# Expert stage of a decoder-trunk layer: fixed units of 128 rows, shared units of 4 experts x 32 rows, floating units from rank 160

**Profile.** The page is one execution under the profiler, slowest core; times in us unless marked ns, Lnnn a source line. Parts: engine busy times, 40 slices in busy tenths (PEclk is TensorE's granted clock), DMA queues, the critical chain, the costliest instruction groups (busy, mean ns, idle before and its releaser), DMA issues.

```text
span 1771.3 us, 31442 instructions; the slowest of 8 cores (1752.8 to 1771.3 us)
## 1 busy us (share of the span) xinstructions
PE 1030.6 (58%) x9847; PEld 673.1 (38%) x9921; DVE 831.7 (47%) x1920; ACT 746.1 (42%) x1565; POOL 561.8 (32%) x587
## 2 busy tenths in 40 slices
PE   0145266877777777777867286750756567676000
PEld 0123045655556555655546154440322223333000
DVE  1214556565656575756643165655112112122687
ACT  1131065656565656655554053320322224354333
POOL 3133232322232232323221134434211113242687
PEclk9955579898888998988877598865888888899555
DMA  8913399765656665665590452203799999943565
GB/s 149 234 24 95 97 110 115 98 84 71 75 70 78 75 86 69 83 81 63 63 39 3 105 208 71 69 32 104 231 326 331 330 332 316 324 171 140 209 220 171
DMA packets 98512, 245.89 MB, mean 139 GB/s; under 512 B 38591, under 2 KB 47848, under 8 KB 91024
## 3 DMA queue, kind: packets, MB, share of 16 engines
q0 software_dynamic: 51360, 112.66, 38.3%
q1 hardware_dynamic: 46992, 131.22, 24.2%
HBM read 283.66 MB, written 104.16 MB: 219 GB/s over the span
## 4 chain that ended last, share of the span: by engine, by line
PE 29%; DMA 22%; DVE 17%; issue 14%; ACT 10%; POOL 4%; DVEq 1%; another core or an unknown queue 1%; POOLq 1%; ACTq 1%; SPq 0%; PEldq 0%
DMA y_buf<-ys 11%; DMA mix_all<-w_pack,idxw 4%; DVE cb L1500 3%; PE pf L2524 3%; PE pb L1045 3%; PE pf L2138 2%; DMA rb<-y_buf,y_row 2%; PE pf L1158 2%; PE pf L1172 2%; POOL tbl L2375 1%; DMA w_st<-w_in 1%; PE pf L1165 1%; DMA w_out_bf<-w_out 1%; PE pf L1111 1%; PE pf L1253 1%
## 5 line engine op out<-in xcount | busy, mean ns | idle before, releaser
L1500 DVE SCALAR_TENSOR_TENSOR cb<-gT,cw,cb 128x256 f32<-128x256 f32 x288 | 168.1, 587 | 72.2 <-ACT cb L1313 50.7
L2524 PE MATMUL pf<-wb_early,xTu 128*128 128x512 bf16 x312 | 90.5, 442 | 48.1 <-DMA wb_early<-w_pack 32.0
L2627 DVE TENSOR_TENSOR hh<-pf,sg 128x256 bf16<-128x256 f32 x64 | 27.2, 425 | 187.8 <-ACT sg L2560 134.6
L1045 PE MATMUL pb<-xT,w_in_bf 128*128 128x256 bf16 x768 | 106.6, 286 | 8.2 <-issue 5.3
L2138 PE MATMUL pf<-w_out_bf,mixT 128*128 128x512 bf16 (+1 forms) x258 | 72.8, 435 | 66.1 <-ACT mv L2177 27.7
L2634 DVE COPY ys<-pf 128x512 f32<-128x512 f32 x64 | 44.0, 688 | 124.5 <-DMA y_buf<-ys 117.1
L2566 ACT COPY ys<-pf 128x512 f32<-128x512 f32 x64 | 37.5, 586 | 144.8 <-DMA y_buf<-ys 136.9
L1045 PEld LDWEIGHTS pb<-xT,w_in_bf 128*128 128x128 bf16 x768 | 71.8, 102 | 29.5 <-issue 18.2
L2542 ACT COPY xTu<-pb 128x1024 bf16<-128x1024 bf16 x64 | 65.2, 1021 | 38.9 <-PE pb L2488 38.5
L1158 PE MATMUL pf<-PT 64*64 64x64 f32 x1024 | 49.5, 240 | 53.0 <-ACT PT L1407 44.2
L2672 POOL DMA_INDIRECT xg<-x1h,ufix x32 | 32.2, 1008 | 142.6 <-PE pb L2488 138.6
(11 more groups left out here) (536 smaller groups left out, 2956.1 us busy)
## 6 DMA issues: line engine op xcount, KB each, us to landing
y_buf<-ys SPq DMA_DIRECT2D x64, 512.0 KB
wb_early<-w_pack SPq DMA_DIRECT2D x20, 1536.0 KB, 24.3
mix_all<-w_pack SPq DMA_DIRECT2D x12, 1536.0 KB, 23.5
w_pack<-w_gate POOLq DMA_DIRECT2D x32, 512.0 KB, 19.4
w_pack<-w_up POOLq DMA_DIRECT2D x32, 512.0 KB, 24.5
w_pack<-w_down POOLq DMA_DIRECT2D x32, 512.0 KB, 26.9
w_st<-w_in SPq DMA_DIRECT2D x8, 1412.0 KB, 13.7
xf<-x_p SPq DMA_DIRECT2D x16, 512.0 KB, 4.2
```

Of the source, the lines that this page charges most:

```text
L1045: ins = t.matmul(W[c % 2][:, 0:ST], lhsT=k.w_in_bf[:, kc, 768 + c * 128:768 + (c + 1) * 128], rhs=xT[m % 2][:, kc, :], start=kc == 0, stop ...
L1500: v.scalar_tensor_tensor(out=cb[:, c, :], in0=gT[:, c, j:j + ST], scalar=k.cw[:, j, c:c + 1], in1=cb[:, c, :], op0=ALU.mult, op1=ALU.add). ...
L2524: ins = t.matmul(gu[u % 2][:], lhsT=xT[u % 2][:, kc, :], rhs=W[:, :, kc, :], start=kc == 0, stop=kc == 7)
```

**Old kernel.**

| | before |
|---|---|
| time, median of 3 runs | 1790.05 us (1783.15 to 1798.74) |
| span of the profiled execution, slowest core | 1771.3 us |
| spans of the 8 cores | 1752.8 to 1771.3 us |
| busy in the span: PE, DVE, ACT, POOL | 1030.6, 831.7, 746.1, 561.8 us |
| bytes moved by the DMA queues of this core | 245.89 MB |
| expert stage in the trace | about 1221 us to 1628 us |

**Task.**

```python
def hier_moe(x, w_router_group, w_router_expert, w_gate, w_up, w_down):
...
    g_top_p, g_top = lax.top_k(g_prob, 1)
...
    e_top_p, e_top = lax.top_k(jax.nn.softmax(e_sel, axis=-1), TOP_K)
    e_top_p = e_top_p / jnp.sum(e_top_p, -1, keepdims=True)
    expert_id = g_top * EXPERTS_PER_GROUP + e_top
    gates = g_top_p * e_top_p
    combine = jnp.sum(jax.nn.one_hot(expert_id, N_EXPERTS, dtype=jnp.float32) * gates[..., None], axis=1)
    h = jax.nn.silu(jnp.einsum('nd,edf->nef', xt, w_gate)) * jnp.einsum('nd,edf->nef', xt, w_up)
    h = h * combine.astype(h.dtype)[..., None]
    y = jnp.einsum('nef,efd->nd', h, w_down)
```

**Change tried.**

- The table gets 18 rows of 128 for each expert in place of 17, and its ranks start at an offset of 96 (`PAD`), so that rank 161 begins a row.
- The units are now 72: 32 fixed ones ("F", ranks 1 to 128 of an expert), 8 shared ones ("Q", ranks 129 to 160 of four experts, 32 rows each), and 32 floating ones ("f", ranks above 160). A shared unit writes partitions 32j to 32j+31 of its PSUM tile with a matmul of its own for each expert j: 32 matmuls of 512 columns for gate and up in place of 8, 16 for down in place of 4.
- The order is no longer all fixed ones first: after every fourth fixed unit comes its shared one, and from expert 8 on a floating unit follows each fixed one. Four floating units (numbers 0 to 3, which are filled first) stay at the end.
- Six weight buffers serve the fixed and shared units (three of them lie in `mix_all`, which grows by one row block) and all six are filled during `proj`. The later loads are issued from ScalarE, four at a time, after a shared unit has ended. Floating units use a seventh buffer, and buffers 2 and 3 at the end.
- Index columns of fixed and shared units are clamped to the last token instead of skipping empty slots, so the zero fills of the row buffers go. The lists of floating units are computed between units 0 to 3 instead of ahead of the first unit. There are four output buffers in place of three.

```diff
@@ -2390,8 +2392,11 @@
             if s == 3:
                 s_.wait_ge(*k.w_cast.all())
             if 3 <= s < 6:
-                s_.dma_start(out=k.wb_early[s - 3][:], in_=k.w_pack[(s - 3) * 128:(s - 2) * 128, :]).then_inc(
-                    *k.w_early[s - 3].did())
+                s_.dma_start(out=k.wb[s - 3], in_=k.w_pack[(s - 3) * 128:(s - 2) * 128, :]).then_inc(*k.w_in[s - 3].did())
+            if s in (6, 12, NT + 1):
+                e = {6: 3, 12: 4, NT + 1: 5}[s]
+                s_.wait_ge(*pe_o.at(f"mt{min(s - 1, NT)}"))
+                s_.dma_start(out=k.wb[e], in_=k.w_pack[e * 128:(e + 1) * 128, :]).then_inc(*k.w_in[e].did())
...
-NB = 5
+NB = 6
 NX = 6
-NY = 3
-UNITS = [("F", e) for e in range(32)] + [("f", j) for j in range(32)]
+NY = 4
+TAIL = 4
+
+
+def unit_order():
+
+    units = []
+    back = list(range(31, TAIL - 1, -1))
+    for e in range(NE):
+        units.append(("F", e))
+        if e >= 8:
+            units.append(("f", back.pop(0)))
+        if e % 4 == 3:
+            units.append(("Q", e // 4))
+            if 3 <= e // 4 <= 6:
+                units.append(("f", back.pop(0)))
+    return units + [("f", j) for j in range(TAIL)]
...
+    def pe_up(t, u):
+        kind, q = UNITS[u]
+        if kind != "Q":
+            t.wait_ge(*w_landed(u))
+        t.wait_ge(*act_u.at(f"x{u}"))
+        if u >= 2:
+            t.wait_ge(*dve_u.at(f"g{u - 2}"))
+        for kc in range(8):
+            if kind == "Q":
+                for j in range(4):
+                    r = slice(j * REST, (j + 1) * REST)
+                    ins = t.matmul(gu[u % 2][r, :], lhsT=xT[u % 2][:, kc, r], rhs=up(wb[(4 * q + j) % NB])[:, :, kc, :],
+                                   start=kc == 0, stop=kc == 7)
+            else:
+                ins = t.matmul(gu[u % 2][:], lhsT=xT[u % 2][:, kc, :], rhs=up(wb[buf(u)])[:, :, kc, :], start=kc == 0,
+                               stop=kc == 7)
+        ins.then_inc(*pe_u.did(f"g{u}"))
...
     def pe(t):
...
-        t.wait_ge(*dve_i.at("t2"))
-        t.transpose(out=k.f[5][0:NE, 128:256], in_=tr[:], identity=k.idf[:]).then_inc(*pe_i.did("tr"))
         pe_rows(t, 0)
         for s in range(NU + 1):
-            if s == 2:
+            if s == 5:
+                t.wait_ge(*dve_i.at("t2"))
+                t.transpose(out=k.f[5][0:NE, 128:256], in_=tr[:], identity=k.idf[:]).then_inc(*pe_i.did("tr"))
+            if s == 7:
                 t.wait_ge(*dve_i.at("tlf"))
...
+    def w_load(a, e):
+        a.wait_ge(*pe_u.at(f"y1{AT['Q', (e - NB) // 4]}"))
+        a.dma_start(out=wb[e % NB], in_=k.w_pack[e * 128:(e + 1) * 128, :]).then_inc(*k.w_in[e % NB].did())
...
+            if s >= 2 and UNITS[s - 2][0] == "Q":
+                q = UNITS[s - 2][1]
+                for e in range(4 * q + NB, min(4 * q + NB + 4, NE)):
+                    w_load(a, e)
...
         v.wait_ge(*pe_i.at("cnt"))
-        v.tensor_copy(out=ufix[:], in_=k.f[5][:, 0:NE]).then_inc(*dve_i.did("ufix"))
+        v.tensor_scalar(out=ufix[:], in0=k.f[5][:, 0:NE], scalar1=float(NTOK - 1), scalar2=None, op0=ALU.min).then_inc(
+            *dve_i.did("ufix"))
+        v.tensor_scalar(out=uquad[:], in0=k.f[5][:, 96:104], scalar1=float(NTOK - 1), scalar2=None, op0=ALU.min).then_inc(
+            *dve_i.did("uquad"))
...
-        p.iota(thr_i[:], pattern=[[128, 16]], base=128, channel_multiplier=0).then_inc(*iot.did("thr"))
+        p.iota(thr_i[:], pattern=[[128, 16]], base=FIX + REST, channel_multiplier=0).then_inc(*iot.did("thr"))
...
-        for i in range(NX):
-            p.memset(xg[i][:], 0.0).then_inc(*xz.did("z"))
-        p.wait_ge(*xz.own())
         for u in range(NX):
             x_gather(p, u)
+        p.memset(w_flt[:], 0.0).then_inc(*wz.did("z"))
```

More of the change, by code:

```diff
@@ L33 @@
 LQ = -0.5 * math.log(128.0)
+FIX = 128
+REST = 32
+PAD = 96
+TROW = 18
+EMPTY = 4095
+NU = 72
 class Steps:
@@ L141, in tensors @@
     k.x1h = k.nc.dram_tensor("x1h", [NTOK, D], BF16, kind="Internal").ap()
-    k.tbl = k.nc.dram_tensor("tbl", [NE * 17 * 128, 1], I32, kind="Internal").ap()
+    k.tbl = k.nc.dram_tensor("tbl", [NE * TROW * 128, 1], I32, kind="Internal").ap()
     k.w_pack = k.nc.dram_tensor("w_pack", [NE * 128, 6144], BF16, kind="Internal").ap()
-    k.y_buf = k.nc.dram_tensor("y_buf", [64 * 128, D], F32, kind="Internal").ap()
+    k.y_buf = k.nc.dram_tensor("y_buf", [NU * 128, D], F32, kind="Internal").ap()
 def consts_alloc(k, sb):
@@ L173, in consts @@
     kk = sb("kk", [128, NT + 1, 8])
-    none = sb("none", [128, 544], I32)
+    none = sb("none", [128, TROW * NE], I32)
     const_in = Landed(k, "const_in")
@@ L293, in sample_attention @@
     scs = sb("scs", [NS * 3, 1536])
-    ncsT = sb("ncsT", [NS * 3, 1536])
+    ncsT = scs
     ext = sb("ext", [128, 12, NS, 7])
@@ L2299, in route_b @@
         v.wait_ge(*dve_p.own())
-        v.tensor_scalar(out=posi[:n, :, lo:hi], in0=pos[:n, :, lo:hi], scalar1=-1.0, scalar2=None, op0=ALU.add).then_inc(
+        v.tensor_scalar(out=posi[:n, :, lo:hi], in0=pos[:n, :, lo:hi], scalar1=float(PAD - 1), scalar2=None, op0=ALU.add).then_inc(
             *dve_p.did("pi"))
@@ L2407, in proj, with y_place @@
     sp(k.nc.sync)
-NB = 5
+NB = 6
 NX = 6
-NY = 3
-UNITS = [("F", e) for e in range(32)] + [("f", j) for j in range(32)]
+NY = 4
[12 more added lines that the diff above has]
+    return units + [("f", j) for j in range(TAIL)]
+UNITS = unit_order()
+AT = {x: u for u, x in enumerate(UNITS)}
+def y_place(u):
+    kind, j = UNITS[u]
+    return {"F": j, "Q": NE + j, "f": NE + NE // 4 + j}[kind]
 def moe(k, sb):
-    mix_flat = k.mix_all[:].rearrange("p a b -> p (a b)")
-    wb = [k.wb_early[j][:] for j in range(3)] + [mix_flat[:, 0:6144], mix_flat[:, 6144:12288]]
+    w_flt = sb("w_flt", [128, 6144], BF16)
+    wb = k.wb + [w_flt[:]]
     xg = [sb(f"xg{i}", [128, D], BF16) for i in range(NX)]
@@ L2427, in moe @@
     tfix = sb("tfix", [NE, 128], I32)
+    tquad = sb("tquad", [8, 4, REST], I32)
     tflt = sb("tflt", [NE, 128], I32)
     tff = sb("tff", [NE, 128])
+    tqf = sb("tqf", [8, 128])
     tlf = sb("tlf", [NE, 128])
     ufix = sb("ufix", [128, NE], I32)
+    uquad = sb("uquad", [128, 8], I32)
     uflt = sb("uflt", [128, NE], I32)
@@ L2439, in moe @@
     cnt = sb("cnt", [128, NE])
-    big = sb("bigq", [128, NE, NE])
+    big = ys[NY - 1][:].rearrange("p (a b) -> p a b", b=NE)
     nf = sb("nf", [128, NE])
@@ L2449, in moe, with buf @@
     bigt = sb("bigt", [128, NT + 1, NE])
-    fs = sb("fs", [128, NT + 1])
-    ge = sb("ge", [128, NT + 1])
+    fs = sb("fs", [128, 2, NT + 1])
+    fq = sb("fq", [128, 2, NT + 1])
+    fr = sb("fr", [128, 2, NT + 1])
     y_row = k.y_row
     fix_in = Landed(k, "fix_in")
+    quad_in = Landed(k, "quad_in")
     flt_in = Landed(k, "flt_in")
-    w_in = {("F", i): k.w_early[i] if i < 3 else Landed(k, f"wF_in{i}") for i in range(NB)}
-    w_in.update({("f", i): Landed(k, f"wf_in{i}") for i in range(NB)})
+    wf_in = {i: Landed(k, f"wf_in{i}") for i in (2, 3, NB)}
+    f_buf = lambda j: (2, 3, NB, 2)[j] if j < TAIL else NB
+    f_turn = {i: [j for kind, j in UNITS if kind == "f" and f_buf(j) == i] for i in (2, 3, NB)}
+    def buf(u):
+        kind, j = UNITS[u]
+        return j % NB if kind == "F" else f_buf(j)
     def w_landed(u):
-        kind = UNITS[u][0]
-        return w_in[kind, u % NB].at(sum(UNITS[v][0] == kind for v in range(u % NB, u + 1, NB)))
+        kind, j = UNITS[u]
+        if kind == "F":
+            return k.w_in[j % NB].at(j // NB + 1)
+        return wf_in[f_buf(j)].at(f_turn[f_buf(j)].index(j) + 1)
     x_in = [Landed(k, f"xu_in{i}") for i in range(NX)]
@@ L2466, in moe @@
     scan = [f"f{j}" for j in range(5)]
-    iot = Steps(k, "unit_iota", "thr io prt e big")
-    dve_i = Steps(k, "unit_dve", ["tf", "thr", "io", "prt", "ufix", "cnt", "gt", "nf"] + scan
+    iot = Steps(k, "unit_iota", "thr io prt e")
+    dve_i = Steps(k, "unit_dve", ["tf", "tq", "thr", "io", "prt", "ufix", "uquad", "cnt", "gt", "nf"] + scan
                   + ["fb", "cmp", "E", "idxw", "oh", "ohf", "fE", "t1", "t2", "tri", "tlf", "uflt"]
-                  + [f"{a}{j}" for j in range(2) for a in ("s", "r", "g", "a", "b", "c", "d", "y")])
+                  + [f"{a}{j}" for j in range(2) for a in ("s", "r")] + ["q0", "q1", "q2", "q3", "q4", "q5", "q6", "q7", "y"])
     pe_i = Steps(k, "unit_pe", "fix cnt tr flt")
@@ L2476, in moe @@
     dve_u = Steps(k, "u_dve", [x for s in range(NU + 1) for x in (([f"g{s}"] if s < NU else []) + ([f"y{s - 1}"] if s else []))])
-    AT_YROW = 12
+    AT_YROW = 16
     gu = k.f[0:2]
     hp = k.f[4][:].bitcast(BF16)
+    up = lambda w: w[:, 0:4096].rearrange("p (a c f) -> p a c f", a=2, c=8)
+    down = lambda w: w[:, 4096:6144].rearrange("p (c n) -> p c n", c=2)
     def pe_rows(t, u):
@@ L2490, in pe_rows, with pe_down @@
         ins.then_inc(*pe_u.did(f"x{u}"))
+    def pe_up(t, u):
[15 more added lines that the diff above has]
+        ins.then_inc(*pe_u.did(f"g{u}"))
+    def pe_down(t, u):
```

(193 more changed lines are left out.)

6 lines of the change are left out of this document (1 added, 5 removed).

**Estimate beforehand.** The prediction took bytes and PE as nearly level bounds of the expert stage: 15 us start + 295 us units + 12 us shared + 25 us waits = 347 us, against 407, giving 1735 us for the kernel, between 1700 and 1768.

**After the run.** The kernel now needs 5.1% more time.

| | before | after |
|---|---|---|
| time, median of 4 runs | 1791.23 us (1783.15 to 1798.74) | 1888.05 us (1876.43 to 1906.98) |
| ratio to before, 95% interval | | 1.0513 (1.0453 to 1.0573) |
| span of the profiled execution, slowest core | 1771.3 us (core 2) | 1885.0 us (core 0) |
| expert stage, median of 8 cores | 410.5 us | 509.5 us |
| from its last matmul to the end of the span, median | 141 us | 140 us |

The stage is counted on each core from the issue of the load of the fixed row lists to the last matmul of the stage. The kernel became 97 us slower, and the stage alone became 99 us longer. The cores form two dies of four; in the run of 1906.98 us, in two of the ten runs of the third experiment and in the profile of that experiment one die was slower than the other, so the ratios leave these runs out and that profile is read on the other die.

What follows compares the result with a forecast made beforehand.

Steps and rivals of the forecast that it cites:

- a stage of 347 us: Expert stage: start, units, shared units and waits add up to 347 us, against 407 us before.
- 15 us of start: Start of the expert stage: the 11.5 us wait for the lists mostly goes, leaving 15 us.
- 72 units of 4.1 us: Whole expert stage: PE, ACT and their hand-overs need 4.1 us a unit, 295 us for the 72 units.
- 12 us for the shared units: Shared units: 48 matmuls for 12, overlapping on separate parts of the array, add 1 to 2 us each, 12 in all.
- 25 us for waits: Expert stage: bytes and PE are nearly level and loads come in bursts of four, so 25 us of waits are added.
- a saving of 57 us: Expert stage, 347 us against 407: saving put at about 57 us, of which the projection may give back 2.
- the empty units fill the waits for bytes: Expert stage: empty units, before run after the byte-bound part, now fill waits for bytes; 72 units at 4.1 us need 295 us.
- 94 MB forecast: Expert stage's transfers: bytes fall from about 113 to 94 MB, 285 us at 329 GB/s.
- 1 to 4 were forecast: Floating units with work: 1 to 4 expected with the threshold at 160, against about 16 before.
- The one way to a slower kernel that the forecast named: Shared units: column groups don't overlap, 36 more matmuls each at about 0.3 us, 85 us, ending near 1810 us; slower 0.05.

Runs made afterwards that it cites:

- the third experiment: All 32 floating units placed behind the fixed and shared ones, gathers in turn over five buffers, else as the kernel after: 1783.22 us over ten runs, ratio to before 1.0001.

**Why the prediction was wrong.**

The prediction was 1735 us (1700 to 1768), faster than the 1790 us before: a stage of 347 us in place of 407, as 15 us of start, 72 units of 4.1 us, 12 us for the shared units and 25 us for waits. It measured 1888 us, 5.1% slower, with a stage of 509.5 us. (The forecast wrote a saving of 57 us; 407 - 347 is 60. The slip does not matter here.)

- **The main cause.** The 28 floating units in the middle of the stage all gather their weights into one buffer. The gather of a floating unit may start only when the down matmuls of the floating unit before it have ended, with a single other unit between. By then PE has already run the gate and up matmuls of that other unit, and it is ready for the next floating one 0.6 us after the gather's issue, while the gather takes 3 us or more. So PE stands before nearly each of them until the gather has landed: 143.5 us in 26 stands on the slowest core, for gathers of which nearly all move nothing. With these 28 gathers left out and all else kept, the kernel took 1727.7 us, 0.973 of the time before, and the stage 346 us.
- **The step that failed.** The forecast had the empty units fill the waits for bytes, at 4.1 us each, with 25 us of waits in all. The 4.1 us were those of the end of the old order, where the gathers went in turn to five buffers and a gather was issued 12.5 us before the matmuls that use it. The new order puts 28 of them on one buffer, two units apart, and the time from the issue to PE's being ready for it fell to 0.6 us. The wait for this buffer stood at nothing in the sum; it measured 143.5 us. A pair of a floating and a fixed unit took 12.25 us, and 8.46 us without the gather. That an empty gather has a price at all was readable in the kernel: the wait of PE on the buffer's semaphore is there, whether bytes move or not.
- **Where the stage's loss lies.** 509.5 - 345.9 = 164 us belong to this wait and what follows from it. Some 62 us are gathers behind the bursts of four fixed loads: with these loads cut to a ninety-sixth the standing fell from 143.5 to 81.7 us and the stage, in one run, to 441.5 us. About 82 us are the 26 stands that are left then, 3.1 us each; the longest of them, 10.1 us, is behind real weight gathers of the last units, the others come with the DMA engines about 30% busy. The rest of the 164, some 20 us, is not taken apart. The matmuls behind the stands cost more than that by themselves: the gate and up matmuls of the floating units were busy for 91.9 us on core 0, and for 54.8 us with the gathers left out, 37 us less; part of it must have come back as other waits. Another estimate goes by pairs: 28 x (12.25 - 8.46) = 106 us without the bursts. Both say that the larger part needs no bursts.
- **The clock.** The granted clock was 0.74 in the stretch of 1380 to 1420 us and 1.00 in that stretch with the gathers left out. The gate and up matmuls of floating units had a median of 631 ns in the one kernel and 379 ns in the other; PE had stood 2.6 to 21 us before nearly every slow group. The Trainium skill ("TensorE: Matmul & The Clock Gate", section "HAM oscillation — how this bites in real kernels") tells of such alternation between the levels in kernels where PE keeps waiting; the trace agrees.
- **It is the distance, not the gather.** With all floating units at the end, their gathers spread over five buffers, empty units followed each other at 4.03 us with no wait for a gather; the kernel took 1778 us. With one buffer kept, but its gate and up part released after the gate and up matmuls, the kernel took 1802 us, although GpSimd issued 32 gathers more.
- **What was right.** The bytes: 94 MB forecast, 95.15 MB measured, and at most three floating units with rows per core where 1 to 4 were forecast. The stage without those waits: 347 us forecast, 346 us measured with the 28 gathers left out; that it fits to 1 us is partly luck, as the first gate and up matmul came 10.6 us after the start and not 15 (core 0), and 12 us of the sum were not needed, as follows. The one way to a slower kernel that the forecast named did not come either. It was that the four small matmuls of a shared unit, each on its own group of PE's columns, would run one after the other; but the 32 matmuls of a shared unit took 1.84 us in the chain, no more than the 8 of a fixed one (1.74 to 1.90 us). The Trainium skill ("TensorE: Matmul & The Clock Gate", section "Why this matters for your kernels") has 2.38 times for three such tiles; with four of them, issued without a break, it came to about 4 times here.
- **The rival was missing.** The forecast gave a chance of 0.05 to a slower kernel, and named one way to it, the column groups. The waits of the new order, each with what releases it and how far ahead of its use, were not gone through.

**What to carry to other kernels.**

Where buffers are filled in turn, the price is set by the time from a buffer's release to its next use: if the engine that bounds the stage needs it sooner than issue plus landing (here 3 us quiet, 11.5 us behind a burst), it stands on nearly every turn, even where the transfer moves nothing. Count that time from the order in which the engine runs its work, not in units: two units apart left 0.6 us here, as PE takes the down matmuls of a unit after the next unit's gate and up. When work is moved between stages to fill gaps, recount this time for every buffer it takes along. If memory has no room for a second buffer, releasing the part that is done with first gives much of it back: 99 of the 164 us here.

**What the runs showed of the hardware.**

- An indirect gather whose indices are all out of bounds still takes 2.96 us from issue to landing, and 11.51 us with four 1.5 MB loads of another queue just issued. With these loads cut to 16 KB each, PE's stands before such gathers were 2.6 to 4.5 us long, with one exception of 10.1 us, behind gathers of real weights. The Trainium skill ("DMA: Bandwidth & Descriptors", section "Queues, rings and completion order") has each DMA engine take turns between its queues packet by packet; that a gather without data still pays 8.5 us more is of that kind, but no run here separates the turns from other causes.
- Matmuls of 128x32 by 512 columns on four column groups, each with a moving operand of its own, run fully side by side: 32 took 1.84 us, as long as 8 full ones.
- Of 14 stands of PE of 2.6 to 2.8 us on core 0 of the kernel after, 13 were followed by 8 matmuls in 2.8 to 3.6 us, and one by 8 in the 1.89 us of an undisturbed stretch.
